# Dispatching the experts' tokens one chunk at a time, in column groups of TensorE, with VectorE turning the rows

### What is the reference?

```python
def hier_moe(tokens, w1, b1, w2, b2, w_gate, w_up, w_down):   # 4 groups of 8 experts
    p_grp, grp = lax.top_k(softmax(tokens @ w1 + b1), 1)
    ...
    top_val, top_idx = lax.top_k(lg2, 2)                      # two experts of that group
    gate = p_grp * softmax(top_val)
    return grouped_experts(tokens, grp * 8 + top_idx, gate, w_gate, w_up, w_down)

# grouped_experts: for each expert e and its tokens xb
    ys = (silu(xb @ w_gate[e]) * (xb @ w_up[e])) @ w_down[e]  # 1024 -> 512 -> 1024
    out = zeros.at[slot_tok].add(ys * slot_w[:, None])
```

### Which lines change?

The dispatch now makes one chunk, the next one: for each tile of 128 tokens, four matmuls in the four column groups of TensorE, each with a 32-column 0/1 matrix as weights and 256 columns of the token rows moving. The result (32 slots in each of four groups of rows, 256 columns) is turned by one VectorE transpose from PSUM into `xe`; ScalarE copies nothing of it any more, and the token rows are stored in another order of columns for it. The 0/1 matrix is made by three small VectorE instructions per chunk, from slot numbers that are lowered by 32 each time, in place of two that read a table of slots. On TensorE the order in a chunk is now gate, up, first half of the combine, dispatch, second half, down; on VectorE the product of gate and up and its transpose come ahead of the additions of the first half. The four dispatch products, eight 0/1 matrices and slot tables ahead of the loop become one dispatch and two matrices.

```diff
@@ -238,20 +237,18 @@

         acc = H
         h_tok = v3(b12, 0, 4, D)
-        xe_wide = b12[:, 4096:6144]
         comb_t, weighed = b12[:, 6144:6656], v3(b12, 6656, 2, 512)
         y_sb, xe = b12[:, 7680:7936], v3(b12, 7936, KD, CAP)
         spread = v3(b3, 0, 4, 512)
-        disp_at = 2048
+        picked, one_hot = b3[:, 2048:2304], b3[:, 2304:2432]
         silu_g, hid, hid_t = [b3[:, 3072 + P * i:3200 + P * i] for i in range(3)]
-        slot_a, slot_b = [b3[:, 3456 + 80 * i:3536 + 80 * i] for i in range(2)]
-        h_q = b3[:, 3616:4640]
+        picks, caps = v3(b3, 3456, 2, 4), v3(b3, 3464, 2, 4)
         diag = [b12[:, 6656:7168], b12[:, 7168:7680], b3[:, 3616:4128], b3[:, 4128:4640]]

         route, logit_t = v3(b3, 4640, 4, 36), b3[:, 4784:5040]
         sel, one1, one2, tmp32, ml = [v3(b3, 4784 + 128 * i, 4, NE) for i in range(5)]
         slot_e, nch = v3(b3, 5424, 4, NE), [b3[:, 5552 + 32 * i:5584 + 32 * i] for i in range(3)]
-        small, chunk_base = b3[:, 5648:5776], b3[:, 5776:5812]
+        small = b3[:, 5648:5776]
         slot_id, lane = b3[:, 5812:5813], sm[:, 26:27]
         n_chunks, key, later = [b3[:, 3616 + 40 * i:3649 + 40 * i] for i in range(3)]
         ahead, here, product, base_diag = [b3[:, 3744 + 32 * i:3776 + 32 * i] for i in range(4)]
@@ -500,27 +497,24 @@
                     turn_piece(pieces[2][-1])
                 mark(f"router_pieces{layer}")
                 taken()
-                s = {k: sem(f"{k}{layer}") for k in ("disp_ready", "xq_full", "xq_taken", "xe_taken", "hq_ready",
-                                                      "gate_full", "up_full", "hid_ready", "y_full",
+                s = {k: sem(f"{k}{layer}") for k in ("disp_ready", "xs_full", "xe_taken", "gate_full", "up_full", "hid_ready", "y_full",
                                                       "y_taken", "comb_ready", "part_full", "part_added")}

-                def dispatch(b, part, buf):
-
-                    for kk in range(2):
-                        for t in range(tiles):
-                            last = pe.matmul(b[:, kk * P:(kk + 1) * P], part(t, kk),
-                                             b3[:, bass.ds(disp_at + t * P + buf, P)],
-                                             start=(t == 0), stop=(t == tiles - 1))
-                    last.then_inc(s["xq_full"], 1)
-
-                pe.wait_ge(s["disp_ready"], 8)
-                for q in range(4):
-                    dispatch(bank[q], lambda t, kk: h_tok[:, t, (2 * q + kk) * P:(2 * q + kk + 1) * P], 0)
+                def dispatch(n):
+
+                    pe.wait_ge(s["disp_ready"], n + 1)
+                    for t in range(tiles):
+                        for m in range(4):
+                            last = pe.matmul(bank[3][32 * m:32 * m + 32, 0:256], one_hot[:, 32 * t:32 * t + 32],
+                                             h_tok[:, t, 256 * m:256 * m + 256],
+                                             start=(t == 0), stop=(t == tiles - 1), tile_position=(0, 32 * m))
+                    last.then_inc(s["xs_full"], 1)
+
+                dispatch(0)
                 for i in range(4):
                     pe.wait_ge(sem(f"diag_ready{layer}"), i + 1)
                     group("a", lambda b: pe.matmul(b[:, 0:ntok], ones_c[:, :], diag[i][:, 0:ntok], start=True, stop=True))
                 mark(f"spread{layer}")
-                pe.wait_ge(s["xq_taken"], 4)

                 def combine(n, half):

@@ -564,19 +558,16 @@

                             expert_loaded(0)
                             pe.wait_ge(s["xe_taken"], n + 1)
+                            four_lanes(bank[0], xe, wg, KD, P).then_inc(s["gate_full"], 1)
+                            expert_loaded(1)
+                            four_lanes(bank[1], xe, wu, KD, P).then_inc(s["up_full"], 1)
                             if j == 0:
                                 pe.reg_load(bound[2], cum[0:1, bass.ds(e + 2, 1)])
                             else:
                                 pe.reg_load(bound[0], cum[0:1, bass.ds(e + 1, 1)])
                                 pe.reg_load(bound[1], cum[0:1, bass.ds(e + 2, 1)])
-                            four_lanes(bank[0], xe, wg, KD, P).then_inc(s["gate_full"], 1)
                             combine(n, 0)
-                            expert_loaded(1)
-                            four_lanes(bank[1], xe, wu, KD, P).then_inc(s["up_full"], 1)
-                            pe.wait_ge(s["disp_ready"], n * 2 + 16)
-                            pe.wait_ge(s["xq_taken"], n + 4)
-                            pe.wait_ge(s["hq_ready"], n + 1)
-                            dispatch(bank[3], lambda t, kk: v3(h_q, 0, 4, 256)[:, t, kk * P:(kk + 1) * P], ((n + 4) % 8 // 4) * (tiles * P))
+                            dispatch(n + 1)
                             combine(n, 1)
                             expert_loaded(2)
                             pe.wait_ge(s["hid_ready"], n + 1)
@@ -1121,7 +1112,7 @@
                     ins = tt(route[:, c:tiles:nc_, :], v3(b, P * c, 2, 64)[:, :, 0:36], rb, ALU.add)
                     (taken if c == nc_ - 1 else step)(ins)
                 done()
-                step(dv.tensor_scalar(chunk_base, cn("iota", 0, 36), 64.0, None, ALU.mult))
+                step(dv.memset(caps, float(CAP)))
                 step(dv.memset(nch[1], 1.0))
                 l1, l2 = route[:, 0:tiles, 0:NG], route[:, 0:tiles, NG:36]
                 g = [small[:, 4 * i:4 * i + tiles].unsqueeze(2) for i in range(8)]
@@ -1225,40 +1216,32 @@
                 done()
                 dv.sem_inc(sem(f"placed{layer}"), 1)

-                s = {k: sem(f"{k}{layer}") for k in ("disp_ready", "gate_taken", "up_full", "hid_made", "hid_ready", "part_full",
-                                                      "part_added")}
-                width = tiles * 32
-                blocks = MOST // 4 + AHEAD // 4
-                def slot_table(first, last):
-
-                    if tiles == 4:
-                        for out, slots in ((slot_a, g[0]), (slot_b, g[1])):
-                            step(tt(v3(out, 4 * first, last - first, 4), fl(slots).unsqueeze(1).broadcast_to([P, last - first, 4]),
-                                    chunk_base[:, 2 * first:2 * last:2].unsqueeze(2).broadcast_to([P, last - first, 4]),
-                                    ALU.subtract))
-                    else:
-                        for t in range(2):
-                            for out, slots in ((slot_a, g[0]), (slot_b, g[1])):
-                                step(tt(v4(out, 4 * first, last - first, 2, 2)[:, :, t, :],
-                                        slots[:, t, :].unsqueeze(1).broadcast_to([P, last - first, 2]),
-                                        v3(chunk_base, 2 * first, last - first, 2), ALU.subtract))
-                    done()
-
-                def place_tokens(n, at):
-
-                    o = b3[:, bass.ds(disp_at + at, width)]
-                    dv.tensor_scalar(o, cn("iota", 0, width), slot_a[:, bass.ds(n, 1)], None, ALU.is_equal) \
+                s = {k: sem(f"{k}{layer}") for k in ("picked", "disp_ready", "xs_full", "xe_taken", "gate_taken", "up_full", "hid_made",
+                                                      "hid_ready", "part_full", "part_added")}
+                own, both = picks[:, :, 0:tiles], v4(picked, 0, 2, tiles, CAP)
+                step(dv.tensor_copy(own[:, 0, :], fl(g[0])))
+                step(dv.tensor_copy(own[:, 1, :], fl(g[1])))
+                done()
+                dv.sem_inc(s["picked"], 1)
+
+                def place_tokens(n):
+
+                    dv.wait_ge(s["picked"], n * 2 + 1)
+                    tt(both, cn("iota", 0, CAP).unsqueeze(1).unsqueeze(1).broadcast_to([P, 2, tiles, CAP]),
+                       own.unsqueeze(3).broadcast_to([P, 2, tiles, CAP]), ALU.is_equal).then_inc(s["picked"], 1)
+                    dv.wait_ge(s["picked"], n * 2 + 2)
+                    tt(one_hot[:, 0:tiles * CAP], picked[:, 0:tiles * CAP], picked[:, tiles * CAP:2 * tiles * CAP], ALU.add) \
                         .then_inc(s["disp_ready"], 1)
-                    dv.wait_ge(s["disp_ready"], n * 2 + 1)
-                    dv.scalar_tensor_tensor(o, cn("iota", 0, width), slot_b[:, bass.ds(n, 1)], o, ALU.is_equal, ALU.add) \
-                        .then_inc(s["disp_ready"], 1)
-
-                slot_table(0, 1)
-                for n in range(4):
-                    place_tokens(n, n * width)
-                slot_table(1, blocks)
-                for n in range(4, AHEAD):
-                    place_tokens(n, n * width)
+                    tt(own, own, caps[:, :, 0:tiles], ALU.subtract).then_inc(s["picked"], 1)
+
+                def turn_slots(n):
+
+                    dv.wait_ge(s["xs_full"], n + 1)
+                    dv.transpose(xe.rearrange("p k s -> p (k s)"), bank[3][:, 0:256]).then_inc(s["xe_taken"], 1)
+
+                place_tokens(0)
+                turn_slots(0)
```

(38 more changed lines are left out.)

### Where does the old version spend its time?

How to read it: one execution, slowest core, us unless ns; L and a number is a source line. 1 busy time by engine, 2 the same in 40 slices (tenths; PEclk the granted TensorE clock), 3 DMA queues, 4 the chain that set the end, 5 groups by cost and what they waited for, 6 DMA issues and landing times.

```text
span 2039.0 us, 55781 instructions
## 1 busy us (share of the span) xinstructions
PE 1824.0 (89%) x22868; PEld 1303.2 (64%) x22869; DVE 972.0 (48%) x2272; ACT 556.2 (27%) x1099; POOL 566.3 (28%) x431
## 2 busy tenths in 40 slices
PE   7999979999999998898988986666668999999998
PEld 4444466666666665554676764545447677788887
DVE  3797164666666666455444532222336995210001
ACT  2001243333333333214433422122223314210000
POOL 0000025666666663001014432222239000100000
PEclk9999989999999998999989988888888999999999
DMA  9854166889999999932059999999996356443320
GB/s 368 312 194 165 42 254 270 363 340 425 425 425 423 427 425 406 334 117 73 1 222 416 408 428 428 430 428 428 430 417 245 124 185 229 146 143 117 131 104 21
DMA packets 109380, 574.34 MB, mean 282 GB/s; under 512 B 4976, under 2 KB 10224, under 8 KB 84592
## 3 DMA queue, kind: packets, MB, share of 16 engines
q1 hardware_dynamic: 108720, 570.72, 70.0%
q10 hardware_dynamic: 576, 2.43, 0.3%
HBM read 572.08 MB, written 1.05 MB: 281 GB/s over the span
## 4 chain that ended last, share of the span: by engine, by line
PE 69%; DMA 19%; DVE 7%; issue 3%; SPq 2%; ACT 2%; DVEq 0%
PE bank L352 24%; PE bank L560 18%; DMA ring<-in_expert_w_down 13%; PE bank L532 6%; PE bank L511 6%; PE bank L982 4%; DMA ring<-in_expert_w_gate 2%; PE bank L609 2%; DVE b L1042 2%; ACT b L1862 1%; DMA ring<-in_conv_w_in 1%; PE bank L898 1%; PE bank L423 1%; DMA ring<-in_attn_w_in 1%; DMA ring<-in_expert_w_up 1%
## 5 line engine op out<-in xcount | busy, mean ns | idle before, releaser
L560 PE MATMUL bank<-ring,b 128*32 128x128 f32 (+1 forms) x13600 | 527.7, 308 | 119.4 <-issue 50.4
L560 PEld LDWEIGHTS bank<-ring,b 128*32 128x32 f32 x13600 | 397.7, 115 | 304.3 <-issue 210.1
L1042 DVE TENSOR_TENSOR h_t<-h_t,bank 128x512 f32<-128x512 f32 (+1 forms) x696 | 350.6, 566 | 446.5 <-PE bank L532 446.5
L1862 ACT ACTIVATE b<-bank 128x256 f32<-128x256 f32 (+6 forms) x464 | 178.4, 397 | 1157.9 <-PE bank L352 398.0
L352 PE MATMUL bank<-h_t,ring 128*128 128x256 f32 (+1 forms) x1600 | 427.8, 430 | 4.9 <-ACT h_t L1862 2.5
L352 PEld LDWEIGHTS bank<-h_t,ring 128*128 128x128 f32 x1600 | 309.6, 194 | 117.0 <-issue 77.1
L2308 POOL TENSOR_SCALAR b<-b 128x1024 f32<-128x1024 f32 (+1 forms) x85 | 195.2, 2297 | 58.7 <-POOL b L2316 33.6
L2316 POOL TENSOR_TENSOR b<-b 128x512 f32<-128x512 f32 (+1 forms) x85 | 89.3, 1051 | 421.6 <-PE bank L532 421.6
L532 PE MATMUL bank<-b 32*128 32x512 f32 (+1 forms) x1392 | 172.9, 568 | 5.4 <-DVE h_t L1042 4.7
L2311 POOL TENSOR_TENSOR b<-b,b 128x1024 f32<-128x1024 f32 (+1 forms) x85 | 161.4, 1899 | 7.1
L1042 DVE TENSOR_TENSOR b<-b,bank 128x128 f32<-128x128 f32 (+3 forms) x124 | 49.8, 406 | 200.7 <-PE bank L352 155.0
(11 more groups left out here) (298 smaller groups left out, 1510.0 us busy)
## 6 DMA issues: line engine op xcount, KB each, us to landing
ring<-in_expert_w_gate SPq DMA_DIRECT2D x64, 2048.0 KB, 13.7
ring<-in_expert_w_up SPq DMA_DIRECT2D x64, 2048.0 KB, 15.9
ring<-in_expert_w_down SPq DMA_DIRECT2D x64, 2048.0 KB, 16.0
ring<-in_ada_w SPq DMA_DIRECT2D x24, 2048.0 KB, 15.4
ring<-in_w_mod SPq DMA_DIRECT2D x12, 2048.0 KB, 8.5
ring<-in_w_in SPq DMA_DIRECT2D x6, 2048.0 KB, 10.5
ring<-in_w_ffn_gate SPq DMA_DIRECT2D x5, 2048.0 KB, 7.7
ring<-in_w_ffn_up SPq DMA_DIRECT2D x5, 2048.0 KB, 7.8
```

The costliest lines, as they stand in the source:

```text
L560: last = pe.matmul(b[32 * m:32 * m + 32, 0:width], lhs[:, k, :], rhs[:, k, m * width:(m + 1) * width], start=(k == 0), stop=(k == nk - 1), ...
L1042: return dv.tensor_tensor(o, a, b, op)
L1862: return ac.activation(o, i, f, **kw)
```

### How long did it take before?

| | |
|---|---|
| time, median of 3 | 2038.86 us (2032.32 to 2039.28) |
| the profiled execution's own time | 2040.79 us |
| its span | 2039.0 us |
| TensorE busy | 1824.0 us (89%) |
| VectorE, ScalarE, GpSimd busy | 972.0, 556.2, 566.3 us |
| DMA | 574.34 MB, mean 282 GB/s |
| granted TensorE clock, mean | 0.951 |

### Did it help?

Change in run time: +0.62%.

| | before | after |
|---|---|---|
| time, median of 5 | 2037.33 us (2032.32 to 2039.28) | 2048.77 us (2047.57 to 2051.05) |
| span of the profiled execution | 2039.0 us | 2046.9 us |
| VectorE, ScalarE busy | 972.0, 556.2 us | 995.7, 418.1 us |
| layer 0, first gate to last half of the combine | 482.8 us | 504.7 us |

The ratio is 1.0062, 95% interval 1.0052 to 1.0073: slower by 0.6%, 11.4 us.

A forecast was written before the change was run, and what follows sets the result against it. TensorE was taken to set the pace in layer 0, with layer 1's loop limited by DMA. Stalls of +34 us and -12 us from the shorter starts gave +22, a little taken off: 2058 us, range 2042 to 2070.

The forecast's parts named there:

- The main cause, the order: Layer 0: only the dispatch lies between the combine's halves, so TensorE stands 0.7 us in each of 48 chunks, +34 us.
- The shorter start: Ahead of the loop: dispatch of 9 us becomes about 2, no 3 us wait for matrices; -9 us layer 0, -3 layer 1.
- the rest of layer 1: Layer 1 after its start: DMA share stays at 1.00, new stalls fall into waits for weights, so 0.
- TensorE's own work hardly shrinks: Layer 0 products: new dispatch expected at 1.93 us, like down, against 2.05 us for the old; no term in the sum.
- took 3 off: Off the sum of +22 us: a little less, as part of a stall may fall where weights are late.
- The way to the other side: Layer 0: additions keep just ahead, start alone counts, -12 us and somewhat less between products, 2024 us; faster by over 0.5%: 0.09.

### Why the forecast held, and where its sum was off

The forecast was 2058 us, slower by 19; measured were 2048.77 us, slower by 11.4, inside the stated range of 2042 to 2070.

**The main cause, the order, was named rightly.** The changed kernel is slower because the second half of the combine now waits 0.69 us for VectorE's additions in every chunk of layer 0, which costs more than the new dispatch saves. In layer 0 the two halves of the combine share four PSUM banks, which VectorE must add away between them; additions and half together take 3.64 us, and the next half starts 0.06 us after the last addition. The change took the up product from between the halves, leaving 1.07 us of the half and 1.93 us of the dispatch. The forecast put the wait at 0.7 us in each of 48 chunks, +34 us; the trace shows that size, and TensorE's waits for these additions rose from 3.2 to 36.1 us. Two runs show that it is the order and not the new dispatch: the old dispatch with the new order took 2064.51 us, against 2037.23 for the kernel before on the same chip, and the new dispatch with the old order 2018.76 us. Of the order it is TensorE's: putting the down product between the halves of the changed kernel, with VectorE's order left as it is, took the wait of 0.69 us away, and 22.8 us with it (2025.95 us). VectorE's additions begin 1.16 us after the start of the half either way, and the clock granted in this loop was 1.00 before and after.

**The shorter start was sized rightly.** The forecast put it at -9 us in layer 0 and at -3 in layer 1, the second without a row of that layer's start. The first gate of layer 0 came 9.7 us sooner; in layer 1 the stretch from the first dispatch to the first gate shrank from 6.65 to 2.93 us, 3.7 us. That the rest of layer 1 would add nothing, its new stalls falling into waits for weights, holds in sum: in its loop TensorE waited 19.7 us for the additions, where it had waited 1.5, and yet the stretch from the last combine of layer 0 to that of layer 1 became 3.7 us shorter. Within it the way to the first gate became 8.5 us shorter and the loop 4.8 us longer, at a DMA share of 1.00 both times. 3.7 of the 8.5 us are the start; why the other 4.8 move to and fro was not followed.

**The step that missed: that TensorE's own work hardly shrinks.** The forecast compared single products (1.93 us for the new dispatch against 2.05 for the old) and set their change to zero. It came to about -11 us, if all idle but the waits for the additions is counted with the work: the loop of layer 0 grew by 22.0 us while those waits grew by 32.9. What shrank were mainly the borders between products. With the loads of the loop bounds ahead of the gate, as in the kernel before, the changed kernel needs 5.50 or 5.62 us (one load or two) for down, gate and up, which now follow each other; before, with the combine between gate and up, it was 5.67 or 5.79. That is 0.17 us a chunk, and the dispatch is shorter by 0.05 us (1.98 from its start to the next product's before, 1.93 after): some 10 us over 48 chunks. It cannot be told to the microsecond: two idle stretches of 2.2 and 1.3 us in the loop before, whose cause the trace does not show, are gone after, and the loads cost some 2 us more at their new place. The 11 us are what parts the sum of the forecast from the outcome. In the two profiled executions the waits make +32.9 us, TensorE's work -11, the start -9.7, layer 1 with the way to it -3.7 and the rest of the program -0.6: +8 us, where the forecast, with the work at zero, had +22 and took 3 off.

With the new dispatch in the old order, where it follows up, a border shows by itself: the same up product gave way to the dispatch 1.77 us after its start, against 1.88 to the old dispatch, which has another tile form (128 by 128 and not 128 by 32). The Trainium skill, TensorEngine Tiling (Array Packing), section Tiling Modes, says that changing the tiling mode, not just the tile, drains TensorE. The times fit that: 0.11 us at this border, and 0.17 us a chunk where gate and up were joined. No run shows the draining itself. The number of waits in TensorE's queue does not explain it: with down between the halves, three waits stand between the dispatch and down, and down began 1.76 us after the dispatch; with the new dispatch in the old order the combine, of another form, began 1.84 us after the dispatch.

**Idle that only changed its place.** In the changed kernel TensorE stands 10.8 us before the first half of the combine in layer 0, 31 times 0.3 to 0.4 us, behind the loads of the loop bounds (registers that TensorE's queue reads from SBUF for the next experts), which the change put there. It looks like a second price of the order, but it is hardly one: with the loads put back ahead of the gate the kernel took 2050.85 us, no less than the 2048.77 of the change, and the idle of the weight loads stood between down and gate, 0.49 us, as it did before the change, 0.53 us.

**The way to the other side did not come.** It was that the additions might keep just ahead and the time be 2024 us. They did not; but a kernel with the new dispatch and without the wait reaches 2018.76 us.

**Span and median.** The profiled spans differ by 7.9 us and the medians by 11.4. The kernel before varies by 7 us over its runs, and its profiled execution took 2040.79 us, 3.5 us above its median; that of the changed kernel took 2048.77 us, its median.

### What carries over to other kernels?

When two users of the same buffers are spaced by other work, that work is a cushion: before moving a product out from between them, add up what is left and compare it with the time until the buffers come free. A change of several parts can hide a gain behind a loss; here the dispatch was worth -18.5 us and the order +27.3, and a run of each part alone showed it. After a stall is removed, look for the next limit: with down put between the halves the chunks got 36 us shorter in sum and the layer only 23.8, as its last experts then waited for their weights.

### What did the runs show of the hardware?

- A product gave way sooner to one of the same tile form than to one of another: 1.77 us from the start of up to the start of a dispatch in the same column groups, 1.88 us to one over the whole array. Down, gate and up in a row took 5.50 us (5.62 with two register loads), and 5.67 us (5.79), without the combine itself, with the row-group combine between gate and up and the register loads at the same place.
- A transpose of 128 by 256 float32 from PSUM to SBUF on VectorE took 0.44 us, beside 0.31 us for 128 by 128 within SBUF. In this kernel it took the place of ScalarE's copies, whose busy time fell by 138 us; no run shows what that alone was worth.
- Loads of registers from SBUF in TensorE's queue can cost TensorE time wherever among the products they stand: between up and the combine one load left no idle and two left 0.3 to 0.4 us; ahead of the gate a chunk took 0.14 us longer with one load and 0.15 us less with two than with them between up and the combine.
